# Decoder block: x's first tile loaded ahead of the weights, and q and k opened on half of the channels

### What does this kernel compute?

```python
# per batch entry: x (2048, 1024), c (1024,), all float32
mod = silu(c) @ w_ada + b_ada                   # (6144,)
shift1, scale1, gate1, shift2, scale2, gate2 = split(mod, 6)
h = rms_norm(x, norm1_g) * (1 + scale1) + shift1
b_gate, c_gate, u, q, k, v = split(h @ w_in, 6) # each 512 wide
y_conv = b_gate * causal_conv3(c_gate * u, conv_w)
q = rms_norm(q per head of 64) ; k = rms_norm(k per head of 64)
y_attn = stick_breaking_attention(q, k, v)      # 8 heads, causal:
#   z = q k^T / 8 ; a = exp(log_sigmoid(z) + later sums of log(1 - sigmoid(z))) ; o = a v
x = x + gate1 * (concat(rms_norm(y_conv), rms_norm(y_attn)) @ w_out)
h2 = rms_norm(x, norm2_g) * (1 + scale2) + shift2
x = x + gate2 * (square(relu(h2 @ w_ff1)) @ w_ff2)
```

### What was edited?

The first tile of x is issued first on SyncE's queue, its first two blocks ahead of the small constants, and GpSimd's queue starts its first ada chunk only when those two have landed. The ada chunks come in the order 2, 0, 3, 1, with the first halves (channel blocks 0 to 3) of w_in blocks 3 and 4 after chunk 0, and their second halves after chunk 1. The scale and shift are formed in two halves. For the first tile, channel blocks 4 to 7 leave PSUM unmodulated through ScalarE, and a new VectorE task "TM" modulates each in place. Seven of the eight Q groups (four before) run their first halves ahead of their second. Several constants of the planner are changed, and with them the order of tasks over the whole kernel.

```diff
--- before.py
+++ after.py
@@ -48,7 +48,7 @@
 
 FSTEPS = [(0, 0), (1, 0), (2, 0), (3, 0)] + [(q, t) for q in (3, 0, 1, 2) for t in (1, 2, 3)]
 HALVES = ("Q", "V", "C", "F1", "F2")
-ADA_HEAD = (0, 1, 2, 3)
+ADA_HEAD = (2, 0, 3, 1)
 ADA_MID = (6, 7, 8, 9, 4, 5, 11, 10)
 GATE = (4, 5, 10, 11)
 
@@ -57,7 +57,7 @@
 
     k = task[0]
     if k == "T":
-        return task[1] == 0 and task[2] % 2 == 0
+        return task[1] == 0 and (task[2] > 3 or task[2] % 2 == 0)
     if k == "N":
         return task[1] > 0 and task[2] % 2 == 0
     if k == "F1":
@@ -67,7 +67,7 @@
 
 def apart(task):
 
-    return task[0] == "Q" and task[1] == 0 and task[2] < 4
+    return task[0] == "Q" and task[1] == 0 and task[2] < 7
 
 
 def group(task):
@@ -88,8 +88,8 @@
     def weave(a, b, n):
         return [x for i in range(max(len(a), len(b)) // n + 1) for x in a[i * n:i * n + n] + b[i * n:i * n + n]]
 
-    q = [("A", ci) for ci in ADA_HEAD] + norm(0)
-    q += [("Q", 0, m, h) for h in range(2) for m in range(4)] + [("Q", 0, m, h) for m in range(4, 8) for h in range(2)]
+    q = norm(0) + [("A", ci) for ci in ADA_HEAD]
+    q += [("Q", 0, m, h) for h in range(2) for m in range(7)] + [("Q", 0, 7, h) for h in range(2)]
     for m in (3, 2, 1, 0):
         q += val(0, m)
     q += norm(1)
@@ -165,8 +165,8 @@
     if k == "F1":
         return 0.61 if on_act(t) else 1.41
     if k == "A":
-        return 0.61 if t[1] in GATE else (0.5 if t[1] == 3 else 0.09)
-    return {"X": 1.14, "XN": 0.665, "T": 0.455, "QB": 0.665, "V": 0.6, "SC": 0.08, "SA": 0.08, "AF": 0.3, "W": 1.2, "O": 0.67, "NS": 1.15, "NN": 0.67,
+        return 0.61 if t[1] in GATE else (0.4 if t[1] < 2 else 0.09)
+    return {"X": 1.14, "XN": 0.665, "T": 0.455, "TM": 0.25, "QB": 0.665, "V": 0.6, "SC": 0.08, "SA": 0.08, "AF": 0.3, "W": 1.2, "O": 0.67, "NS": 1.15, "NN": 0.67,
             "N": 0.455, "F2": 1.41}[k]
 
 
@@ -175,7 +175,7 @@
 MASK = False
 LATE1 = None
 LATE2 = 0
-QFIRST = 2.0
+QFIRST = 4
 ALIAS = False
 
 
@@ -215,8 +215,8 @@
 
 
 HOLD = 0.0
-AGE_A, AGE_D, AGE_S = 1.0, 0.0, 10.0
-LOOK = 80
+AGE_A, AGE_D, AGE_S = 0, 1, 10
+LOOK = 30
 CUT = 24
 
 
@@ -249,18 +249,17 @@
         if k == "T":
             t, kc = x[1:]
             w = tile_ops(t - 2, Q) if t >= 2 else []
-            op("P", x, *[("D", ("XN", t, b)) for b in range(4)], *w, ("P", ("A", 3)) if t == 0 and kc >= 6 else None)
-            op("A" if on_act(x) else "D", x, ("P", x), *([("D", ("A", c)) for c in ADA_HEAD]))
-        hT = lambda t: [("A" if on_act(("T", t, kc)) else "D", ("T", t, kc)) for kc in range(8)]
+            op("P", x, *[("D", ("XN", t, b)) for b in range(4)], *w)
+            op("A" if on_act(x) else "D", x, ("P", x), *([("D", ("A", c)) for c in ADA_HEAD if t or c % 2 == 0]) if t or kc < 4 else [])
+            if t == 0 and kc > 3:
+                op("D", ("TM", t, kc), ("A", x), ("D", ("A", 1)))
+        hT = lambda t, hs=(0, 1): [("D", ("TM", t, kc)) if t == 0 and kc > 3 else ("A" if on_act(("T", t, kc)) else "D", ("T", t, kc)) for h in hs for kc in range(4 * h, 4 * h + 4)]
         if k == "Q":
             t, it, h = x[1:]
             if h == 0:
-                op("P", x, ("M", ("win", 3 + it // 4)), *hT(t))
-                if t == 0 and it < 4:
-                    ops[("P", x)][0] = ("M", ("win", 3, 0))
+                op("P", x, ("M", ("win", 3 + it // 4, 0)), *hT(t, (0,)))
             else:
-                if t == 0 and it < 4:
-                    ops[("P", x)].append(("M", ("win", 3)))
+                ops[("P", x)] += [("M", ("win", 3 + it // 4))] + hT(t, (1,))
                 b = ("QB", t, it)
                 n = qb.index(b)
                 op("A", x[:-1], ("P", x), ("P", qb[n - 2]) if n >= 2 else None)
@@ -391,11 +390,13 @@
     move("S", ("x1", 3), 2.0, ("D", ("VA", NU - 1)))
     move("S", ("out", 0), 2.0, ("D", ("F2", 3, 3, 1)))
     for ci in ADA_HEAD:
-        move("G", ("ada", ci), 2.0, ("M", ("x", 0, 1)) if ci == 1 else None)
-    move("G", ("win", 3, 0), 1.0)
-    move("G", ("win", 3), 1.0)
-    for f in (4, 5):
-        move("G", ("win", f), 2.0)
+        move("G", ("ada", ci), 2.0, ("M", ("x", 0, 1)) if ci == 2 else None)
+        if ci % 2 == 0 and ci != 2:
+            for f in (3, 4):
+                move("G", ("win", f, 0), 1.0)
+    for f in (3, 4):
+        move("G", ("win", f), 1.0)
+    move("G", ("win", 5), 2.0)
     for b in range(4):
         move("G", ("x", 1, b), 0.5)
     for f in (1, 2, 0):
@@ -428,7 +429,7 @@
     now = {"P": 5.5, "A": 5.0, "D": 7.0, "S": 2.0, "G": 5.5}
     open_ = {"P": [], "A": [], "D": []}
     order = {"P": [], "A": [], "D": []}
-    links = 6.0
+    links = 4.0
     rank = {x: n for n, x in enumerate(q)}
     bank_at = {b: 0.0 for b in range(8)}
     lru = {b: -1 for b in range(8)}
@@ -501,7 +502,7 @@
                         if apart(o[1]):
                             cand.append((max(t0, ready[o]), r, o, None))
                         continue
-                    if o[1][0] == "Q" and sum(1 for g in bank if g[0] == "Q" and ("D", ("QB",) + g[1:]) not in fin) >= (5 if len(banks()) == 8 else 1):
+                    if o[1][0] == "Q" and sum(1 for g in bank if g[0] == "Q" and ("D", ("QB",) + g[1:]) not in fin) >= (7 if len(banks()) == 8 else 1):
                         continue
                     cand.append((max(t0, ready[o], least), r, o, b))
         best = None
@@ -532,7 +533,7 @@
                 return (ready[o] - (AGE_A if e == "A" else AGE_D), att[x[0]], x[1])
             if x[0] in ("Q", "QB", "QE"):
                 return (ready[o] - QFIRST, 4, 0)
-            if x[0] in slow and e == "D":
+            if x[0] in slow and e == "D" and (x[0] != "XN" or x[1] != 1):
                 return (ready[o] + AGE_S, 9, 0)
             return (ready[o], 5, 0)
 
@@ -754,7 +755,7 @@
     ld_wa = sem("ld_wa")
     ld_xs = [[sem("ld_xs%d_%d" % (t, b)) for b in range(4)] for t in range(4)]
     ld_win = [sem("ld_win%d" % i) for i in range(6)]
-    ld_win3b = sem("ld_win3b")
+    ld_winb = {f: sem("ld_win%db" % f) for f in (3, 4)}
     ld_wo = [sem("ld_wo%d" % i) for i in range(4)]
     ld_x1 = [sem("ld_x1_%d" % i) for i in range(4)]
     ld_ring = [sem("ld_ring%d" % i) for i in range(8)]
@@ -782,10 +783,12 @@
 
     @block.sync
     def _(sp):
+        for b in range(2):
+            sp.dma_start(out=xs[0][b], in_=x_d[b * 128:(b + 1) * 128, :]).then_inc(ld_xs[0][b], 16)
         sp.dma_start(out=vecs[:], in_=vecs_d).then_inc(ld_vecs, 16)
+        for b in range(2, 4):
+            sp.dma_start(out=xs[0][b], in_=x_d[b * 128:(b + 1) * 128, :]).then_inc(ld_xs[0][b], 16)
         sp.dma_start(out=cbf[:], in_=cbf_d).then_inc(ld_cbf, 16)
-        for b in range(4):
-            sp.dma_start(out=xs[0][b], in_=x_d[b * 128:(b + 1) * 128, :]).then_inc(ld_xs[0][b], 16)
         for t in (2, 3):
             for b in range(4):
                 tb = 4 * t + b
@@ -843,6 +846,9 @@
         def win_load(f):
             pool.dma_start(out=flat(win[f]), in_=win_d[f * 128:(f + 1) * 128, :]).then_inc(ld_win[f], 16)
 
+        def win_half(f, h, landed):
+            pool.dma_start(out=flat(win[f])[:, 2048 * h:2048 * h + 2048], in_=win_d[f * 128:(f + 1) * 128, 2048 * h:2048 * h + 2048]).then_inc(landed, 16)
+
         def w1_load(q, h, slot):
             pool.dma_start(out=flat(ring[slot]), in_=wff1_d[(2 * q + h) * 128:(2 * q + h + 1) * 128, :]).then_inc(ld_ring[slot], 16)
 
@@ -850,13 +856,15 @@
             pool.dma_start(out=flat(ring[slot]), in_=wff2_d[(2 * q + h) * 128:(2 * q + h + 1) * 128, :]).then_inc(ld_ring[slot], 16)
 
         for ci in ADA_HEAD:
-            if ci == 1:
+            if ci == ADA_HEAD[0]:
                 pool.wait_ge(ld_xs[0][1], 16)
             pool.dma_start(out=flat(wa_head[ci]), in_=ada_src(ci)).then_inc(ld_wah[ci], 16)
-        for h, landed in ((0, ld_win[3]), (1, ld_win3b)):
-            pool.dma_start(out=flat(win[3])[:, 2048 * h:2048 * h + 2048], in_=win_d[3 * 128:4 * 128, 2048 * h:2048 * h + 2048]).then_inc(landed, 16)
-        for f in (4, 5):
-            win_load(f)
+            if ci == ADA_HEAD[1]:
+                for f in (3, 4):
+                    win_half(f, 0, ld_win[f])
+        for f in (3, 4):
+            win_half(f, 1, ld_winb[f])
+        win_load(5)
         for b in range(4):
             pool.dma_start(out=xs[1][b], in_=x_d[(4 + b) * 128:(5 + b) * 128, :]).then_inc(ld_xs[1][b], 16)
         for f in (1, 2, 0):
@@ -922,10 +930,15 @@
                     after = (0, 0, 1)[p[3]]
                 pe.wait_ge(v_ev, VEV[p] - after)
 
-        def h_ready(t):
-            pe.wait_ge(v_ev, max(VEV[("T", t, kc)] for kc in range(8) if not on_act(("T", t, kc))))
-            if t == 0:
-                pe.wait_ge(a_ev, max(AEV[("T", 0, kc)] for kc in range(0, 8, 2)))
+        def h_ready(t, hs=(0, 1)):
+            if t:
+                pe.wait_ge(v_ev, max(VEV[("T", t, kc)] for h in hs for kc in range(4 * h, 4 * h + 4)))
+            else:
+                if 0 in hs:
```

(34 more changed lines are left out.)

### Where does the old version spend its time?

How to read it: one execution, slowest core, us unless ns; L and a number is a source line. 1 busy time by engine, 2 the same in 40 slices (tenths; PEclk the granted TensorE clock), 3 DMA queues, 4 the chain that set the end, 5 groups by cost and what they waited for, 6 DMA issues and landing times.

```text
span 1000.8 us, 18523 instructions; the slowest of 8 cores (997.1 to 1000.8 us)
## 1 busy us (share of the span) xinstructions
PE 938.3 (94%) x5152; PEld 413.3 (41%) x5152; DVE 689.5 (69%) x1045; ACT 553.7 (55%) x763; POOL 28.5 (3%) x55
## 2 busy tenths in 40 slices
PE   0389999999999989999999999999999999999998
PEld 0234444444434434343434344444444444444443
DVE  1156967867756888987877787967646666665557
ACT  3167889999898878989888931442231111111110
POOL 3000000000000000000000000000000000000000
PEclk9989999999999999999999999999999999999999
DMA  8998202100622251244454567045054041300013
GB/s 166 159 210 191 85 2 53 33 1 1 149 60 69 90 148 38 44 85 84 82 87 71 91 166 244 22 77 93 1 85 77 9 84 22 64 1 1 22 79 153
DMA packets 15502, 80.07 MB, mean 80 GB/s; under 512 B 1712, under 2 KB 1840, under 8 KB 9648
## 3 DMA queue, kind: packets, MB, share of 16 engines
q0 software_dynamic: 7344, 50.33, 29.1%
q1 hardware_dynamic: 8064, 28.56, 8.0%
HBM read 118.73 MB, written 8.39 MB: 127 GB/s over the span
## 4 chain that ended last, share of the span: by engine, by line
PE 88%; DMA 4%; DVE 3%; issue 3%; ACT 2%; DVEq 0%; SPq 0%; POOL 0%; ACTq 0%; POOLq 0%
PE ps L1061 22%; PE ps L1049 22%; PE ps L984 8%; PE ps L1078 6%; PE ps L1028 5%; PE ps L954 5%; PE ps L1072 5%; PE ps L1109 4%; PE ps L1092 4%; PE ps L971 3%; DMA arena<-w_ada 2%; DMA arena<-x 1%; PE ps L1113 1%; PE ps L940 1%; PE ps L1014 1%
## 5 line engine op out<-in xcount | busy, mean ns | idle before, releaser
L1061 PE MATMUL ps<-arena 128*128 128x512 bf16 x1024 | 228.3, 379 | 1.5 <-DVE arena L1392 1.5
L1049 PE MATMUL ps<-arena 128*128 128x512 bf16 x1024 | 228.6, 379 | 0.2 <-issue 0.2
L1419 DVE TENSOR_TENSOR arena<-arena 128x1024 bf16<-128x1024 f32 (+3 forms) x160 | 169.6, 1060 | 61.3 <-ACT arena L1231 59.6
L1204 ACT ACTIVATE arena<-ps 128x512 f32<-128x512 f32 x96 | 57.2, 597 | 242.0 <-PE ps L1049 240.3
L1216 ACT ACTIVATE arena<-ps 128x1024 f32<-128x1024 f32 (+3 forms) x160 | 143.6, 897 | 31.4 <-PE ps L1113 19.2
L1231 ACT ACTIVATE arena<-ps 128x1024 f32<-128x1024 f32 (+3 forms) x160 | 142.7, 892 | 26.4 <-PE ps L1078 24.5
L1392 DVE TENSOR_TENSOR arena<-arena 128x512 bf16<-128x512 f32 x128 | 88.6, 693 | 96.8 <-ACT arena L1204 93.4
L1224 ACT ACTIVATE arena<-arena 128x1024 bf16<-128x1024 f32 (+3 forms) x160 | 149.2, 932 | 8.7 <-ACT arena L1216 0.4
L1061 PEld LDWEIGHTS ps<-arena 128*128 128x128 bf16 x1024 | 98.2, 98 | 121.3 <-issue 7.0
L1049 PEld LDWEIGHTS ps<-arena 128*128 128x128 bf16 x1024 | 98.7, 98 | 118.4 <-issue 3.4
L1399 DVE TENSOR_TENSOR arena<-ps,arena 128x512 f32<-128x512 f32 x128 | 88.4, 690 | 30.5 <-PE ps L1061 27.8
(11 more groups left out here) (90 smaller groups left out, 642.0 us busy)
## 6 DMA issues: line engine op xcount, KB each, us to landing
arena<-w_ff POOLq DMA_DIRECT2D x28, 1024.0 KB, 14.7
arena<-w_ada POOLq DMA_DIRECT2D x12, 1024.0 KB, 10.2
arena<-x SPq DMA_DIRECT2D x16, 512.0 KB, 10.2
out<-arena SPq DMA_DIRECT2D x15, 512.0 KB, 2.6
arena<-x SPq DMA_DIRECT2D x3, 2048.0 KB, 23.8
arena<-w_in POOLq DMA_DIRECT2D x5, 1024.0 KB, 50.7
arena<-w_out SPq DMA_DIRECT2D x8, 512.0 KB, 4.2
arena<-x POOLq DMA_DIRECT2D x4, 512.0 KB, 42.9
```

The lines of the kernel that those rows point to most:

```text
L1049: last = pe.matmul(bank(BANK[g]), lhsT=ring[base + h][:, kc % 4, ffc * 128:(ffc + 1) * 128], rhs=h2T[t][:, kc, :], start=kc == 0, stop=kc ...
L1061: last = pe.matmul(bank(BANK[g]), lhsT=gT[s % 2][:, ffc, tbi * 128:(tbi + 1) * 128], rhs=ring[base + 2 + h][:, ffc % 4, fh * 512:(fh + 1) ...
L1419: dve.tensor_tensor(out=a_v[n % NA][:, :, qlo:512], in0=u_v[n % 4][:, :, qlo:512], in1=r_v[n % 2][:, :, qlo:512], op=ALU.mult).then_inc(v_ ...
```

### How long did it take before?

| What | us |
|---|---|
| Time, median of 3 runs | 1000.77 (1000.01 to 1001.67) |
| Time of the profiled execution | 1002.4 |
| Its span on the slowest core | 1000.8 |
| TensorE busy | 938.3 (94%) |
| VectorE busy | 689.5 (69%) |
| ScalarE busy | 553.7 (55%) |

### What was predicted before the run?

The prediction took loads to bound the kernel until about 43 us, then ScalarE's norms, later TensorE. Loads to about 44, second halves near 47.5, first norm near 49 and 15 us of norms gave 5 us gain: 995.5 us, range 990.5 to 1001.

### Faster or slower?

New time over old: 0.9964, so close to no change.

The changed kernel takes 997.62 us (median of 6) against 1001.39 us of the kernel before (6 runs): ratio 0.9964, 95% interval 0.995 to 0.9977, so about 3.8 us or 0.4% faster. One of the six executions took 1094.74 us with its cores at a lower granted clock; such executions are left out of all ratios and intervals.

What follows compares the result with a forecast made beforehand.

Steps and rivals of the forecast that it cites:

- the forecast 5: Whole kernel: the q and k norms on ScalarE end at about 64 us instead of 68.95, a gain of 5 us.
- 28 q and k matmuls run ahead of the last ada chunk: Head: 28 of the 64 q and k matmuls are done when the loads end at about 44 us, leaving only second halves.
- this reaches the end: Later stages: TensorE is busy 98.15 of 100 us, so what the head gains should reach the kernel's end.
- The last ada chunk was forecast at about 44 us: Head loads: five chunks' worth at 6.5 to 7 us each end at about 44 us, one microsecond later than before.
- The second halves were forecast to start near 47.5 us and the first norm near 49: Head after the loads: second halves start near 47.5 us, the first norm near 49 instead of 53.91.
- the terms it names (1.0, 0.5 and 1.2 to 1.5 us): Between loads and second halves: 1.0 us for ada matmuls, 0.5 for vector operations, 1.2 to 1.5 for four new multiplies.
- The norms were to take 15 us and end at 64 us: ScalarE: the eight q and k norms take 15 us as before and end at about 64 us instead of 68.95.
- The new order is worth 2 us either way: Attention stage: new planner constants reorder it; its idle time is small, so 2 us are allowed either way.
- a way to bring the last chunk to 44 us: Start of loads: x alone is whole by 9 to 10 us; before, x and one chunk took until about 18.

### Why was the prediction right in size and wrong in its path?

The time, 997.62 us, lies in the range of 990.5 to 1001, and the gain of 3.8 us is near the forecast 5. The reasons given for it hold only in part: the forecast was that 28 q and k matmuls run ahead of the last ada chunk, that the norms on ScalarE therefore start and end 5 us earlier, and that this reaches the end.

**The main cause is that x is loaded alone.** With only that edit in the kernel before, it took 999.39 us (ratio 0.998); with only that edit taken out of the changed kernel, 1000.15 us against 997.62. So it gives 2.0 to 2.5 of the 3.8 us, and on TensorE it is a head start of 2.7 us at 50 us and 3.1 us at 980. Beside an ada chunk, x's first two blocks landed at 16.8 us, and GpSimd's queue issued the other three chunks only then; alone they land at 7.9 us, and all chunks are issued by 12 us. From 15 to 20 us the DMA engines' share is 1.02 instead of 0.77. The Trainium skill, DMA: Bandwidth & Descriptors, section Queues, rings and completion order, says that each DMA engine takes turns between the queue rows that have work, packet by packet; the trace agrees in that x took 14.42 us beside the ada chunk and 6.40 us alone.

**The last ada chunk was forecast at about 44 us, one later than before.** It landed at 45.04 us, and in the median of the eight cores its matmuls started 3.1 us later than before (44.5 against 41.4 us): core 7, from which the prediction read 43.05, was late. With x alone and the w_in blocks behind all four chunks that median is 38.4 us. So x alone took 3.0 us off, and the half blocks ahead of the last chunks put 6.1 on.

**The second halves were forecast to start near 47.5 us and the first norm near 49; they came at 48.59 and 50.56.** Of these 1.6 us, 1.0 is the later chunk. From its landing to the second halves the run took 3.55 us; the forecast left 3.5, though the terms it names (1.0, 0.5 and 1.2 to 1.5 us) make only 2.7 to 3.0. The four new multiplies took 1.38 us, in the forecast 1.2 to 1.5. The other half microsecond is TensorE's clock, which the forecast left out: after the idle stretches of 40 to 48.6 us (5.16 and 2.43 us) it was granted 0.50 to 0.65, and the twelve first second-half matmuls took 5.18 us, 0.43 us each, which is the 1.2 GHz level; with 44 unread matmuls put in to keep TensorE busy there eleven took 2.54 us, the 2.4 GHz level, and the first norm came 0.9 us behind the start of the second halves instead of 2.0. The Trainium skill, TensorE: Matmul & The Clock Gate, Part 1, names these two levels, half rate being that of an idle array; this trace agrees. The kernel before opens its q matmuls at this level as well (core 0, windows; the granted clock is third from the end). But there the first norm waits for twenty matmuls in any case, while in the changed kernel it waits for four and each later one for a few more:

```profile
46.00:51.00 5.00, 4.77 (x12) 1.75 (x12) 0.00 (x0) 0.00 (x0) 0.00 (x0) 0.50 1.06 165
```

**The norms were to take 15 us and end at 64 us; they took 17.2 and ended at 67.72.** This is the step that failed. The forecast took ScalarE's 15 us over from the kernel before as a fixed term, but it holds only where ScalarE is fed without gaps, and now it was not: it idled 1.11 us before the second square and 1.23 us before the first logarithm, waiting for TensorE at half clock. With those unread matmuls ahead of them the norms took 15.9 us, so the half clock is about half of the excess; the rest stays with the new openings. In the median of the eight cores, read from their timelines, the norms begin and end so:

| Kernel | First norm, us | Last norm ends, us | Length, us |
|---|---|---|---|
| before | 53.43 | 68.47 | 15.04 |
| before, with x alone | 50.62 | 65.66 | 15.04 |
| changed | 49.90 | 66.74 | 16.73 |
| changed, with the old constants | 50.06 | 67.37 | 17.47 |

So of the forecast 5 us 1.7 were left at the norms' end, and x alone, without the new openings (q and k groups started on half of their channels, ahead of the last chunks), had 2.8. Against x alone the 28 matmuls done early bought 0.7 us at the first norm, and at the last one they cost 1.1 us (0.6 and 1.7 with the old constants in both): they were paid for by the 6.1 us that their weights delayed the ada chunk, and by the gaps in the norms. At 75 us, by the matmul columns that TensorE has worked off, the changed kernel is no further than the one with x alone (a lead over the kernel before of 2.0 us against 2.8).

**"The new order is worth 2 us either way" was the other miss.** Measured by columns worked off, TensorE's lead over the kernel before is 2.0 us at 75 us, 2.2 at 100, -2.7 at 200 and +4.3 at 400, so the order moved it by 5 and by 7 us. The planned order puts twenty value matmuls ahead of the first scores, which start at 72.89 us instead of 67.33, while ScalarE idles 5.71 us; but the lead is still there at 100 us, so this is not what loses it by itself. Between 100 and 200 us the changed kernel has a wait of 1.01 us and eight matmuls at half clock (3.47 us), and the kernel before meets such a stretch only at 361 us (1.43 us, then 3.54); by these rows that is some 2.6 us of the loss and 3.1 of the return, and the rest is open. Over the whole kernel openings and order together add 1.3 to 1.8 us to the gain of x alone; with both but x not alone the ratio is 0.9989, interval 0.9979 to 0.9998, so this part is hardly clear of nothing. That sum is small only because the constants fit this head: with the old constants in the changed kernel it took 1014.62 us, with some 7 us lost, in the mean of the cores, around one wait of TensorE for MLP weights just after 600 us, and the new constants in the kernel before made 1008.29 us. Which of the constants does it is open.

So the gain of 3.8 us came near the forecast 5 by luck: the early matmuls, from which the 5 us were to come, gave nothing at the norms' end, x alone, which the forecast counted only as a way to bring the last chunk to 44 us, gave more than half, and two swings of the order that the forecast did not have added up to little.

That the gain reaches the end was right for the part that keeps the order: TensorE is the limit there, and with x alone in the kernel before a shift of 2.8 us at 75 us is one of 3.1 us at 980 us.

### What carries over to other kernels?

Load first, and alone, the tile whose work is long, if other transfers would only slow it: it cost one wait and gave 2.0 us in the old order and 2.5 in the new. Before a matmul group is opened on half its inputs, count what its weights delay: here the weights of 28 early matmuls put 6.1 us on the load that everything waits for, and the norms behind them ended 1.1 us later than without. A length read from the kernel before (here 15 us of norms) is a bound of one engine only while that engine is fed without gaps; check what feeds it after the change. Where a planner fits the order of the whole kernel to its head, a change of the head must be timed with its constants refitted, and a part taken out with the order frozen; otherwise the experiment measures the order (here up to 17 us), not the part. Even then the frozen order must be read first: with the half blocks loaded behind all ada chunks it made the last ada matmuls wait for the halves, and the run (1004.03 us) said nothing of the old order.

### What did the runs show of the hardware?

Filling TensorE's waits between 40 and 48.6 us with 44 unread matmuls of 256 columns was followed by a granted clock of 0.81, neither the 1.2 nor the 2.4 GHz level, from about 54 to about 216 us, on six of the eight cores in the profiled execution, and by 1015.02 us instead of 997.62. In the four executions six, four, six and two cores show the lower mean clock. The Trainium skill, TensorE: Matmul & The Clock Gate, Part 1, names a peak-current limiter with a clock of 13/16, that is 0.81, for a whole die; here cores 4 and 5 had it and cores 6 and 7 of the same die show none of it, and it ended at 216 us on all six cores while TensorE went on as busy (81.96 of the next 84 us on core 0).
